# Loads of part of the modulation weights issued by GpSimd instead of SyncE, in a decoder block on 8 cores

## The diff under test

The modulation chunks from number 32 on (`i >= 2 * KT`) are issued by GpSimd, the rest of the stream by SyncE as before. Each queue keeps the order of its own chunks and waits for the same events ahead of each; places and the order of use stay. Chunks of the two queues count on semaphores of their own. Three of GpSimd's four roots of head variances now stand between its loads, ahead of the modulation chunks 55, 75 and 94.

```diff
+def by_gpsimd(s):
+    stage, i = STREAM[s]
+    return stage == "mod" and i >= 2 * KT
...
+        mod_landed = [sem(f"mod_landed{i}") for i in range(PLACES)]
+
+        def landing(s):
+            group = [n for n in range(s + 1) if SLOT[n] == SLOT[s] and by_gpsimd(n) == by_gpsimd(s)]
+            return (mod_landed if by_gpsimd(s) else landed)[SLOT[s]], 16 * len(group)
...
+        def load(queue, s):
+            if SLOT_BEFORE[s] is not None:
+                before, b = STREAM[SLOT_BEFORE[s]]
+                if before == "mod":
+                    queue.wait_ge(dot_done, b + 1)
+                else:
+                    queue.wait_ge(chunk_done, done_of(before, b))
...
+            queue.dma_start(ring(s), stream[s]).then_inc(landing(s)[0], 16)
...
-                load(s)
+                if not by_gpsimd(s):
+                    load(sp, s)
...
             def round_w(stage, i):
-                act.wait_ge(landed[SLOT[s]], 16 * (SLOT_USED[s] + 1))
+                act.wait_ge(*landing(s))
...
             def dot(a):
-                dve.wait_ge(landed[SLOT[s]], 16 * (SLOT_USED[s] + 1))
+                dve.wait_ge(*landing(s))
...
-            for group in range(1, 4):
-                root(head_r, head_v, head_v_ready, group, head_r_ready)
+            roots_ahead_of = {M_GATE1 + 23: 1, M_GATE1 + 43: 2, M_GATE1 + 62: 3}
+            for m in range(2 * KT, N_MOD):
+                if m in roots_ahead_of:
+                    root(head_r, head_v, head_v_ready, roots_ahead_of[m], head_r_ready)
+                load(pool, S_AT["mod", m])
             root(head_r, head_v, head_v_ready, 4, head_r_ready)
```

More of the change, by code:

```diff
@@ L426, in block_kernel @@
         block = ctx.enter_context(nc.Block())
+        def load(queue, s):
[5 more added lines that the diff above has]
+                    queue.wait_ge(chunk_done, done_of(before, b))
+            elif SLOT[s] == SILU_PLACE:
+                queue.wait_ge(dot_done, N_MOD)
+            elif SLOT[s] == DIF_PLACE:
+                queue.wait_ge(prob_turned, NDIF)
+            elif SLOT[s] in (KEY_PLACE, VALUE_PLACE):
+                queue.wait_ge(o_done, 4)
+            elif SLOT[s] == Y_PLACE:
+                queue.wait_ge(y_flipped, 3)
+            elif SLOT[s] in H_PLACES:
+                queue.wait_ge(chunk_done, done_of(*H_OPENED[SLOT[s]]))
+            queue.dma_start(ring(s), stream[s]).then_inc(landing(s)[0], 16)
         @block.sync
         def _(sp):
[L431 to L448, removed]
             for i in range(4):
@@ L805, in _ @@
                     s = S_AT["out", n]
-                    pe.wait_ge(landed[SLOT[s]], 16 * (SLOT_USED[s] + 1))
+                    pe.wait_ge(*landing(s))
                     for b in range(NB):
```

## What the kernel has to compute

```python
mod = silu(c) @ w_ada + b_ada                       # (1, 6 x 2048)
sh1, sc1, g1, sh2, sc2, g2 = split(mod, 6)
h = rms_norm(x, norm1_w) * (1 + sc1) + sh1          # x: (512, 2048) f32
rq, rk, rv, rg, dq, dk, dv = split(h @ w_in)        # 7 x 1024 columns
y_ret = silu(rg) * group_norm(retention_chunkwise(rotary(rq), rotary(rk), rv))   # 8 heads
y_dif = rms_norm_head((softmax(q1 k1) - lam * softmax(q2 k2)) @ dv)              # 8 heads
x = x + g1 * (concat(y_ret, y_dif) @ w_out)
h2 = rms_norm(x, norm2_w) * (1 + sc2) + sh2
x = x + g2 * (square(relu(h2 @ w_mlp1)) @ w_mlp2)   # 2048 -> 8192 -> 2048
out = rms_norm(x, final_norm_w)
```

## Baseline

| | |
|---|---|
| time, median of 3 | 998.57 us (998.22 to 998.93) |
| the profiled execution | 994.61 us, span 992.8 us |
| spans of the eight cores | 982.0 to 992.8 us |
| TensorE busy | 852.4 us (86%) |
| VectorE busy | 789.1 us (79%) |
| ScalarE busy | 496.0 us (50%) |
| GpSimd busy | 46.5 us (5%) |
| moved by DMA | 318.89 MB, mean 321 GB/s |

### One profiled run, no edit

One profiled execution on the slowest core, in us unless ns is written; L12 is line 12 of the kernel. 1 busy time (PEld: TensorE's weight loads), 2 busy tenths in 40 slices (PEclk: granted clock), 3 DMA queues, 4 the chain that ended last, 5 costly groups with the idle time before them and its releaser, 6 DMA issues.

```text
span 992.8 us, 9133 instructions; the slowest of 8 cores (982.0 to 992.8 us)
## 1 busy us (share of the span) xinstructions
PE 852.4 (86%) x3544; PEld 665.6 (67%) x3544; DVE 789.1 (79%) x659; ACT 496.0 (50%) x437; POOL 46.5 (5%) x28
## 2 busy tenths in 40 slices
PE   5587887999999999999999998788877777777787
PEld 3465665878877878878778786566655545555575
DVE  4798988787897778968687697888887777777776
ACT  5333337323324243342153474867776666666664
POOL 0222330000010000100010000000000000000000
PEclk9999999898988899888999997889998999999989
DMA  8999999889999999978998899999999999999990
GB/s 266 322 345 325 346 344 335 301 298 336 300 310 344 344 338 337 323 287 288 344 355 280 302 339 339 343 333 342 344 339 336 339 345 334 343 344 341 333 349 37
DMA packets 45084, 318.89 MB, mean 321 GB/s; under 512 B 4977, under 2 KB 5361, under 8 KB 6641
## 3 DMA queue, kind: packets, MB, share of 16 engines
q1 hardware_dynamic: 44608, 318.00, 94.2%
q10 hardware_dynamic: 434, 0.32, 0.2%
HBM read 317.78 MB, written 0.52 MB: 321 GB/s over the span
## 4 chain that ended last, share of the span: by engine, by line
issue 41%; PE 30%; DMA 19%; DVE 7%; ACT 2%; SPq 0%; DVEq 0%; POOLq 0%; POOL 0%; ACTq 0%
DMA early_ring<-stream 17%; PE bank L502 8%; PE bank L507 4%; PE bank L493 3%; PE bank L488 3%; PE bank L489 3%; PE bank L568 3%; DVE early_lo L1160 3%; DVE early_ring L1167 1%; DMA late_ring<-stream 1%; PE bank L627 1%; ACT early_hi L923 1%; DVE late_lo L1160 1%; PE bank L588 1%; PE bank L596 1%
## 5 line engine op out<-in xcount | busy, mean ns | idle before, releaser
L1160 DVE TENSOR_TENSOR early_lo<-early_ring,early_hi 128x2048 fp32r<-128x2048 f32 x85 | 194.3, 2287 | 60.9 <-ACT early_hi L923 60.9
L1167 DVE CUSTOM_DVE_ANT_0 early_ring<-early_ring,silu_c,vec 128x2048 f32<-128x2048 f32 x93 | 217.1, 2345 | 16.0 <-DMA early_ring<-stream 16.0
L923 ACT ACTIVATE early_hi<-early_ring 128x2048 fp32r<-128x2048 f32 x85 | 162.3, 1910 | 132.7 <-DMA early_ring<-stream 69.2
L502 PE MATMUL bank<-early_hi,h 128*128 128x512 f32 x480 | 133.0, 423 | 31.1 <-DVE h L1178 29.0
L502 PEld LDWEIGHTS bank<-early_hi,h 128*128 128x128 f32 x480 | 96.4, 205 | 58.6 <-issue 20.0
L488 PE MATMUL bank<-h,early_hi 128*128 128x512 f32 x212 | 91.1, 430 | 1.1 <-ACT v_tok L937 1.1
L1160 DVE TENSOR_TENSOR early_lo<-early_ring,kept_hi 128x2048 fp32r<-128x2048 f32 x35 | 79.4, 2287 | 14.9 <-ACT kept_hi L923 14.8
L489 PE MATMUL bank<-h,early_hi 128*128 128x512 f32 x212 | 87.7, 414 | 0.0
L923 ACT ACTIVATE kept_hi<-early_ring 128x2048 fp32r<-128x2048 f32 x35 | 66.1, 1904 | 13.3 <-DMA early_ring<-stream 13.2
L493 PE MATMUL bank<-h,early_lo 128*128 128x512 f32 x240 | 69.7, 415 | 2.2 <-DVE early_lo L1160 2.2
L857 PE MATMUL bank<-early_lo,h_pk 128*128 128x512 f32 x148 | 62.5, 422 | 0.0
(11 more groups left out here) (261 smaller groups left out, 1410.2 us busy)
## 6 DMA issues: line engine op xcount, KB each, us to landing
early_ring<-stream SPq DMA_DIRECT2D x231, 1024.0 KB, 13.5
late_ring<-stream SPq DMA_DIRECT2D x50, 1024.0 KB, 23.1
silu_ring<-stream SPq DMA_DIRECT2D x12, 1024.0 KB, 28.3
x_sb<-x_t SPq DMA_DIRECT2D x4, 1024.0 KB, 12.4
h_ring<-stream SPq DMA_DIRECT2D x2, 1024.0 KB, 12.0
rot_sb<-rot SPq DMA_DIRECT2D x2, 512.0 KB, 16.2
decay_sb<-decay SPq DMA_DIRECT2D x2, 512.0 KB, 12.8
last_ring<-stream SPq DMA_DIRECT2D x1, 1024.0 KB, 8.2
```

The lines of the kernel that those rows point to most:

```text
L502: pe.matmul(banks[tb][:], h[:, k, part + tb * P128:part + (tb + 1) * P128], hi[:, at:at + GW], start=k == 0 and part == H_HI, stop=False)
L923: nc.scalar.activation(w_hi(w), ring(s), ACT.Copy).then_inc(hi_ready, 1)
L1160: nc.vector.tensor_tensor(w_lo(w), ring(s), w_hi(w).bitcast(F32), ALU.subtract).then_inc(lo_ready, 1)
L1167: nc.vector.tensor_tensor_reduce(slot, slot, silu_c[:], 1.0, vec[:, V_B + a:V_B + a + 1], ALU.mult, ALU.add, mod[:, a:a + 1]).then_inc(dot ...
```

## Expected

The prediction took the DMA's one stream of chunks to set the end, with TensorE also nearly full at about 200 to 570 us. A 4 us gain less 1.5 us of costs gave 996 us, 8 times in 10 between 987 and 1006.

## Timing with the edit

The kernel now needs 1.1% more time.

The changed kernel took 1006.7 us (median of 4, 1003.58 to 1012.84) against 998.39 us for the kernel before (median of 4): ratio 1.0111, 95% interval 1.0063 to 1.0159. It is slower, by about 11 us by the ratio, 8 us by the two medians. The ratios in this document leave out executions that one die's lower granted clock made clearly longer; the medians beside them are of all executions.

What follows compares the result with a forecast made beforehand.

Steps and rivals of the forecast that it cites:

- That the DMA sets the end: Behind about 570 us, weights stream at 340 GB/s with DMA share 1.00; only DMA idle time won back moves the end.
- The gain: Stretch at 400 us: weights and modulation chunks pass each other, winning back 3 to 5 of 10 us DMA idle time.
- The roots between the loads: GpSimd's queue: three chunks stand behind a root, which may hold VectorE 2 us each; with the sharing, 1 to 2 us.
- The sharing of the engines: Full stretches: weights share engines with later-needed modulation chunks, so their 13.5 us to landing grow; with the roots, 1 to 2 us.
- The strongest way to the other side: Urgent weights land some 3 us later at several steps, VectorE and TensorE stall, about 1004 us; slower in all 0.32.

## Looking back

### Why the prediction was wrong

It forecast 996 us, a small gain, and gave 32% to slower; the kernel became 1.1% slower, 1006.7 us.

**That the DMA sets the end.** This held. From 600 to 900 us the DMA engines are at a share of 0.99 to 1.00 with either kernel, and the time follows how many bytes are behind them when that stretch begins: on one chip and at equal granted clocks the kernel before had moved 180.2 MB by 550 us, and the changed kernel with its third root put behind the last load 177.4 MB; 2.8 MB are 8 us, and 8 us lay between the two times.

**The gain: 3 to 5 us of the DMA's idle time, because chunks can pass each other.** This step failed, and with it the sign of the forecast. It took the waits of SyncE's queue (25.9 us for dots, 13.2 us for matmuls between 395 and 450 us) for chunks held back by others ahead of them. A wait in that view says only that the queue waited; whether the next chunk could have gone is told by the next chunk's own place. Taken place by place, SyncE had issued nearly every chunk as soon as its place was free; all its lateness over 109 loads sums to 9 to 18 us, 0.1 to 0.2 us each. So the DMA engines idled in that stretch because no place was free, and a second queue adds no place: on core 0 of the changed kernel the share in it was 0.81, where the slowest core had 0.80 before.

**The roots between the loads: 2 us each, with the sharing 1 to 2 us in all.** This term was mis-sized, and it is the main cause of the outcome. What is held is not VectorE for 2 us, but the loads that GpSimd has to issue behind the root: on core 4 GpSimd waited 15.0 us for the second root's input and 29.5 us for the third's, so modulation chunk 75 was issued 16.8 us after its place was free and chunks 94 and 95 27.5 and 18.0 us (on the eight cores 16.0 to 18.2, 25.4 to 28.6 and 18.0 us). Between 400 and 550 us the cores then moved 45.7 MB in the median, and 49.3 MB with both roots out of the way, as the kernel before did at such a clock on another chip (49.2; 47.0 in its first profile, at 0.91 to 0.93); the 3.6 MB are 11 us at 337 GB/s. Two of those eight cores had a clock of 0.90; with them left out it is 46.7 MB, and 8 us. With GpSimd issuing only the six chunks that are held and SyncE the other 58, the kernel was just as slow as with all 64: 1.0120 of the time before (1.0057 to 1.0184). With nothing held and 63 chunks still on GpSimd it was 1.0047 (1.0012 to 1.0081), and nine of its ten executions were quicker than all four of the kernel with the six held. The roots can't be ranked: with the third alone moved the ratio was 1.0079 (1.0048 to 1.0109), with both moved 1.0071 (1.0029 to 1.0113), but with the second left in place the cores moved 2.2 MB less between 400 and 450 us than the kernel before on the same chip. The intervals of these ratios overlap, so the shares of the loss are known roughly; that the held chunks alone can make it is shown, and that the costs simply add up is not: 0.5% without holds and 1.2% with holds alone do not sum to the 1.1% of the change.

**The sharing of the engines.** The strongest way to the other side named it: weights that land later, VectorE and TensorE that stall, 1004 us. That this lies near the measured time does not bear it out: at most a part of the loss came this way. Its first part is seen. A modulation chunk issued 2.2 us after a weight landed 5 us ahead of it, and the weight, needed at once, took 17.7 us in place of 11.2. On core 4 between 150 and 250 us the DMA share was 0.89 against 0.94 before. But with a single modulation chunk of that stretch on GpSimd it was 0.90, so that number is no measure of the overtaking. Nor is it likely to have made most of the loss: without held chunks the ratio is 1.0047, 0.5% over in place of 1.1%, though its interval (0.12 to 0.81% over) does not exclude more than half. Of the 0.5% that is left there, some 1.0 us (0.1%) is the end of the program, where GpSimd's DRAIN of 5.8 us now outlasts SyncE's last store. The rest is some 3 to 4 us. That some loss comes early is seen with the third root alone moved: 1.5 MB of its 2.8 MB were missing at 400 us already, ahead of the second root. What costs the rest is not settled between chunks that overtake and a software queue as such: with all chunks of the stage in one software queue, in order and nothing overtaking, the kernel was at 1.0082 (1.0046 to 1.0119), of which about 0.4% is that DRAIN, and the other 0.4% stays too. A second queue of the hardware kind, issued by another engine, wasn't tried.

**The range.** 987 to 1006 us missed the measured 1006.7 us by 0.7 us, and the middle of it had the wrong sign. The wait of an engine that also issues loads should have been costed as the lateness of a load, and the trace of the kernel before had the numbers: on core 6 the place of chunk 75 was free at 400.3 us, the second root's input came at 413.4 us, and a root takes 3 us, which makes 16 us.

### What to carry to other kernels

Before splitting a queue in two, look at each load's place: if the loads go out the moment their places are free, the queue blocks nothing and there is nothing to win. Where an engine both issues loads and waits for another engine's data, each such wait holds every load behind it whose place opens meanwhile; put it at the latest point in the order that its reader allows, or ahead of loads whose places open later anyway. Judge a change ahead of a DMA-bound stage by the bytes moved at the stage's start, with profiles of the same chip at the same granted clock.

### What was not expected of the hardware

- GpSimd's DRAIN at the end of the program grows with the DMAs that it issued: 0.65 us with none, 1.16 with 6, 5.82 with 63, 5.90 with 64, 9.33 with 106, the same on all eight cores. That is about 0.08 us for each, long after all of them had landed, and it counts where GpSimd's last work is near the end.
- GpSimd is busy 0.53 us with each load (61 of them 32.5 us), and issues 0.3 us after the place is free (median), where SyncE takes under 0.1 us.
- The cores of the kernel before took 982.0 to 992.8 us at granted clocks of 0.91 to 0.93, and 970.4 to 981.2 us in a later profile at 0.951 to 0.964; how much of that is the clock and how much the chip is not shown. The changed kernel had two cores at 0.90 in its profile; they spent 150 to 450 us at 0.78 to 0.87 and were the slowest or nearly so (1011.0 and 1003.1 us).
